# Attention by head pairs, with one gate unit per step

**Trace summary.** How to read it: one execution, slowest core, us unless ns; L and a number is a source line. 1 busy time by engine, 2 the same in 40 slices (tenths; PEclk the granted TensorE clock), 3 DMA queues, 4 the chain that set the end, 5 groups by cost and what they waited for, 6 DMA issues and landing times.

```text
span 1092.4 us, 14268 instructions
## 1 busy us (share of the span) xinstructions
PE 1048.2 (96%) x5545; PEld 852.8 (78%) x5545; DVE 412.4 (38%) x570; ACT 371.2 (34%) x605; POOL 168.5 (15%) x238
## 2 busy tenths in 40 slices
PE   6999999999999999999999999899999999999995
PEld 5788878877978878777777787778888888888884
DVE  5368524413511510233333353443443343422225
ACT  5444332511421221333333442354433443311113
POOL 5347323422411200301010130000000000000000
PEclk9999969957956965999999999899999999999998
DMA  7333101000000001422232222223333333222211
GB/s 202 95 88 87 30 1 39 21 1 29 30 1 29 30 1 48 135 68 57 67 128 63 63 97 84 71 77 96 97 98 96 93 102 101 97 86 96 96 58 77
DMA packets 113696, 77.44 MB, mean 71 GB/s; under 512 B 6681, under 2 KB 101970, under 8 KB 113650
## 3 DMA queue, kind: packets, MB, share of 16 engines
q1 hardware_dynamic: 113458, 76.77, 23.2%
q0 software_dynamic: 192, 0.02, 0.0%
HBM read 72.58 MB, written 4.19 MB: 70 GB/s over the span
## 4 chain that ended last, share of the span: by engine, by line
PE 93%; DVE 3%; ACT 2%; issue 1%; DMA 1%; SPq 0%; ACTq 0%; DVEq 0%
PE PS L1395 23%; PE PS L1397 21%; PE PS L1396 21%; PE PS L1545 3%; PE PS L1547 3%; PE PS L1517 2%; PE PS L1713 2%; PE PS L1583 2%; PE PS L1478 2%; PE PS L1586 1%; PE PS L1731 1%; PE PS L1596 1%; PE PS L1632 1%; PE PS L1605 1%; PE PS L1635 1%
## 5 line engine op out<-in xcount | busy, mean ns | idle before, releaser
L1023 DVE TENSOR_TENSOR w_lo<-wraw,w_hi 128x1024 fp32r<-128x1024 f32 (+1 forms) x125 | 155.3, 1243 | 368.9 <-ACT w_hi L708 368.9
L1395 PE MATMUL PS<-hT_hi,w_hi 128*128 128x512 f32 (+1 forms) x664 | 276.2, 416 | 4.4 <-DVE hT_lo L1047 2.6
L1397 PE MATMUL PS<-hT_hi,w_lo 128*128 128x512 f32 (+1 forms) x664 | 265.5, 400 | 0.0
L1396 PE MATMUL PS<-hT_lo,w_hi 128*128 128x512 f32 (+1 forms) x664 | 265.5, 400 | 0.0
L708 ACT ACTIVATE w_hi<-wraw 128x1024 fp32r<-128x1024 f32 (+1 forms) x125 | 131.8, 1054 | 282.5 <-PE PS L1397 281.4
L1395 PEld LDWEIGHTS PS<-hT_hi,w_hi 128*128 128x128 f32 (+1 forms) x664 | 127.5, 192 | 50.9 <-issue 21.9
L1397 PEld LDWEIGHTS PS<-hT_hi,w_lo 128*128 128x128 f32 (+1 forms) x664 | 128.1, 193 | 29.2
L1396 PEld LDWEIGHTS PS<-hT_lo,w_hi 128*128 128x128 f32 (+1 forms) x664 | 128.2, 193 | 24.4 <-issue 0.2
L1395 PE MATMUL PS<-act_hi,w_hi 128*128 (+1 forms) x176 | 69.9, 397 | 0.2 <-DVE prod L1357 0.2
L1397 PE MATMUL PS<-act_hi,w_lo 128*128 (+1 forms) x176 | 69.8, 396 | 0.0
L1396 PE MATMUL PS<-act_lo,w_hi 128*128 (+1 forms) x176 | 69.8, 396 | 0.0
(11 more groups left out here) (260 smaller groups left out, 1446.4 us busy)
## 6 DMA issues: line engine op xcount, KB each, us to landing
wraw<-in_w_ffn_in_dram SPq DMA_DIRECT2D x88, 256.0 KB, 3.1
wraw<-in_w_in_dram SPq DMA_DIRECT2D x82, 256.0 KB, 3.2
wraw<-in_w_ffn_out_dram SPq DMA_DIRECT2D x44, 256.0 KB, 2.7
wraw<-in_w_o_dram SPq DMA_DIRECT2D x16, 256.0 KB, 2.8
xt<-in_x_dram SPq DMA_DIRECT2D x4, 512.0 KB, 5.0
qk_scratch<-stage SPq DMA_DIRECT2D x8, 256.0 KB, 2.7
qkT<-qk_scratch SPq DMA_DIRECT2D x4, 512.0 KB, 5.6
x<-in_x_dram SPq DMA_DIRECT2D x4, 512.0 KB, 6.2
```

Source lines behind the costliest of these rows:

```text
L1023: dve.tensor_tensor(w_lo[:, q, 0:n], wraw[:, s, 0:n], w_hi[:, q, 0:n].bitcast(F32), ALU.subtract)\
L1395: pe.matmul(out_, a_hi, b_hi, start=start, stop=False)
L1396: pe.matmul(out_, a_hi, b_lo, start=False, stop=False)
L1397: return pe.matmul(out_, a_lo, b_hi, start=False, stop=stop)
```

**Timings so far.**

| what | value |
|---|---|
| median of 3 runs | 1099.86 us (1093.89 to 1102.18) |
| span of the profiled execution | 1092.4 us |
| TensorE matmul busy | 1048.2 us, 96% |
| VectorE busy | 412.4 us, 38% |
| ScalarE busy | 371.2 us, 34% |
| chain that ended last, share of TensorE | 93% |
| mean granted TensorE clock | 0.926 |
| attention stage in the profile | from 462.7 us to about 607 us |
| granted clock from 460 to 610 us | 1.00 in every stretch of it |
| half a gate unit, 12 matmuls | 519.72 to 522.59 us |
| output transposes (16 matmuls) | 2.5 us busy, 1.4 us of waiting before them |
| copy of a gate unit out of PSUM | 684 ns mean, 16 times |

**Computes.**

```python
proj = rms_norm(x, norm_mix_g) @ w_in      # [recurrence inputs | q | k | v | gate_a | gate_b]
y_a  = rwkv7_time_mix(...) @ w_up_a        # recurrence over the positions
s    = q @ k.T / 8 - slope[h] * (t_q - t_k)           # -inf where t_k > t_q
y_b  = concat_h(softmax(s) @ v) @ w_up_b
x    = x + (sigmoid(gate_a) * y_a + sigmoid(gate_b) * y_b) @ w_o
x    = x + (silu(g) * u) @ w_ffn_out       # g, u = rms_norm(x, norm_ffn_g) @ w_ffn_in
out  = rms_norm(x, norm_final_g)
```

**Patch.** The loop now goes over 16 steps m (4 head pairs p by 4 query tiles t), and each step takes both heads e of the pair and one whole gate unit. The two score matmuls of a step read different halves of the rows and write different banks. VectorE multiplies the probabilities by the reciprocal sum ahead of their transposes. V becomes the stationary operand, and its product lands transposed in one bank for the pair, so the scaling and the transposes of the output go away. All gate units use bank 0.

```diff
 # GpSimd
-                pool.wait_ge(sc_ready, TT * (h - 1))
+                pool.wait_ge(sc_ready, 2 * TT * (h // 2))
 # ScalarE
-            for p in range(NP_):
-                for k in range(8 * p, 8 * p + 8):
-                    probs(k // TT, k % TT)
-                    if k >= 1:
-                        probs_T(k - 1)
-                    if k % 2:
-                        split_hi(U_GATE + k // 2 + 2, U_GATE + k // 2 + 2)
-                    if k % 8 == 3 and p:
-                        ob_hi(p - 1)
+            def probs(m):
+                n = P * (m % TT + 1)
+                for e in range(2):
+                    act.wait_ge(sc_ready, 2 * m + e + 1)
+                    if m >= 2:
+                        act.wait_ge(pT_mm, 2 * (m - 2) + e + 1)
+                        act.wait_ge(rrec_ready, m - 1)
+                    act.activation(Pr[:, m % 2, e, 0:n], sc[:, m % 2, e, 0:n], ACT.Exp, bias=nmax[:, m % 2, e:e + 1],
+                                   scale=-1.0, accum_out=rsum[:, m % 2, e:e + 1]).then_inc(exp_ready, 1)
+
+            def probs_T(m):
+                n = P * (m % TT + 1)
+                for e in range(2):
+                    act.wait_ge(pT_mm, 2 * m + e + 1)
+                    if m and e == 0:
+                        act.wait_ge(pv_mm, m)
+                    act.activation(PT[:, e].rearrange("p a b -> p (a b)")[:, 0:n], PS[:, 6 + e, 0:n], ACT.Copy)\
+                       .then_inc(PT_ready, 1)
+
+            probs(0)
+            for m in range(TT * NP_):
+                if m + 1 < TT * NP_:
+                    probs(m + 1)
+                probs_T(m)
+                split_hi(U_GATE + m + 2, U_GATE + m + 2)
+                if m % TT == TT - 1:
+                    ob_hi(m // TT)
 # VectorE
+            def weights(m):
+                n = P * (m % TT + 1)
+                dve.wait_ge(exp_ready, 2 * m + 2)
+                dve.reciprocal(rrec[:, m % 2, :], rsum[:, m % 2, :]).then_inc(rrec_ready, 1)
+                dve.wait_ge(rrec_ready, m + 1)
+                for e in range(2):
+                    dve.tensor_scalar(Pr[:, m % 2, e, 0:n], Pr[:, m % 2, e, 0:n], rrec[:, m % 2, e:e + 1], None, ALU.mult)\
+                       .then_inc(Pr_ready, 1)
-                    if t % 2:
-                        n_gate = (TT * h + t) // 2
-                        split_lo(U_GATE + n_gate + 2, U_GATE + n_gate + 2)
-                        dve.wait_ge(w_used, U_GATE + n_gate + 1)
-                        dve.tensor_copy(gates[:, n_gate // 2, n_gate % 2, :], PS[:, n_gate % 2, :])\
-                           .then_inc(gates_stored, 1)
+            score_bias(0)
+            weights(0)
+            for m in range(TT * NP_):
+                if m + 1 < TT * NP_:
+                    score_bias(m + 1)
+                split_lo(U_GATE + m + 2, U_GATE + m + 2)
+                if m + 1 < TT * NP_:
+                    weights(m + 1)
+                dve.wait_ge(w_used, U_GATE + m + 1)
+                dve.tensor_copy(gates[:, m // 2, m % 2, :], PS[:, 0, :]).then_inc(gates_stored, 1)
+                if m % TT == TT - 1:
+                    ob_lo(m // TT)
 # TensorE
+                for e in range(2):                       # attn_scores(m)
+                    r = slice(HD * e, HD * e + HD)
+                    pe.matmul(PS[:, 2 + 2 * (m % 2) + e, 0:P * (t + 1)], qkT[r, 2 * p, t * P:(t + 1) * P],
+                              qkT[r, 2 * p + 1, 0:P * (t + 1)], start=True, stop=True).then_inc(s_done, 1)
...
+                for j in range(t + 1):                   # values(m)
+                    for e in range(2):
+                        ins = pe.matmul(PS[HD * e:HD * e + HD, 1, t * P:(t + 1) * P],
+                                        V_b[:, j, (2 * p + e) * HD:(2 * p + e + 1) * HD], PT[:, e, j, :],
+                                        start=j == 0, stop=j == t)
...
+            def gate(n, half):
                 u = U_GATE + n
-                if k % 2 == 0:
+                if half == 0:
                     take(u)
-                    if n >= 2:
-                        pe.wait_ge(gates_stored, n - 1)
+                    if n:
+                        pe.wait_ge(gates_stored, n)
...
-                    ins = three(PS[:, n % 2, :], w_hi[:, q, w], w_lo[:, q, w], hT_hi[:, kt, :], hT_lo[:, kt, :],
+                    ins = three(PS[:, 0, :], w_hi[:, q, w], w_lo[:, q, w], hT_hi[:, kt, :], hT_lo[:, kt, :],
                                 kt == 0, kt == KD - 1)
...
             attn_scores(0)
-            for k in range(NK):
-                if k + 1 < NK:
-                    attn_scores(k + 1)
-                    gate(k + 1)
-                probs_T(k)
-                if k:
-                    values(k - 1)
-                if k % 8 == 2 and k > 8:
-                    out_T(k // 8 - 1)
+            for m in range(TT * NP_):
+                gate(m, 0)
+                if m + 1 < TT * NP_:
+                    attn_scores(m + 1)
+                probs_T(m)
+                gate(m, 1)
+                values(m)
```

More of the change, by code:

```diff
@@ L217, in build @@
         alibi = sb("alibi", [P, 2, T])
-        sc = sb("sc", [P, 2, T])
-        Pr = sb("Pr", [P, 2, T])
+        sc = sb("sc", [P, 2, 2, T])
+        Pr = sb("Pr", [P, 2, 2, T])
         PT = sb("PT", [P, 2, TT, P])
[L221 to L225, removed]
+        nmax = sb("nmax", [P, 2, 2])
+        rsum = sb("rsum", [P, 2, 2])
+        rrec = sb("rrec", [P, 2, 2])
         at[0] = mixed
@@ L340, in build @@
         sc_ready = sem("sc_ready")
+        exp_ready = sem("exp_ready")
         Pr_ready = sem("Pr_ready")
@@ L345, in build @@
         rrec_ready = sem("rrec_ready")
-        O_ready = sem("O_ready")
-        oT_mm = sem("oT_mm")
         obhi_ready = sem("obhi_ready")
-        obf_ready = sem("obf_ready")
         oblo_ready = sem("oblo_ready")
@@ L679, in _ @@
             link(pool.iota(dist[:].bitcast(mybir.dt.int32), pattern=[[-1, T]], base=T - P, channel_multiplier=1))
-            link(pool.tensor_copy(sc[:, 0, :], dist[:].bitcast(mybir.dt.int32)))
-            link(pool.affine_select(out=dist[:], in_=sc[:, 0, :], compare_op=ALU.is_ge, fill=BIG, base=T - P,
+            link(pool.tensor_copy(sc[:, 0, 0, :], dist[:].bitcast(mybir.dt.int32)))
+            link(pool.affine_select(out=dist[:], in_=sc[:, 0, 0, :], compare_op=ALU.is_ge, fill=BIG, base=T - P,
                                     pattern=[[-1, T]], channel_multiplier=1))
@@ L920, in _ @@
                 act.activation(V_b[:, t, :], PS[:, VB_BANK[t], :], ACT.Copy).then_inc(vb_ready, 1)
[L922 to L937, removed]
-            def ob_hi(p):
-                act.wait_ge(obf_ready, p + 1)
-                act.activation(obT_hi[:, p, :], obf[:], ACT.Copy).then_inc(obhi_ready, 1)
@@ L943, in _ @@
-            for p in range(NP_):
-                for k in range(8 * p, 8 * p + 8):
-                    probs(k // TT, k % TT)
-                    if k >= 1:
-                        probs_T(k - 1)
-                    if k % 2:
-                        split_hi(U_GATE + k // 2 + 2, U_GATE + k // 2 + 2)
-                    if k % 8 == 3 and p:
-                        ob_hi(p - 1)
-            probs_T(8 * NP_ - 1)
-            ob_hi(NP_ - 1)
+            def probs(m):
[7 more added lines that the diff above has]
+                                   scale=-1.0, accum_out=rsum[:, m % 2, e:e + 1]).then_inc(exp_ready, 1)
@@ new lines, in probs_T @@
+            def probs_T(m):
[6 more added lines that the diff above has]
+                       .then_inc(PT_ready, 1)
+            def ob_hi(p):
+                act.wait_ge(pv_mm, TT * (p + 1))
+                act.activation(obT_hi[:, p, :], PS[:, 1, :], ACT.Copy).then_inc(obhi_ready, 1)
@@ L1254, in _ @@
             dve.memset(ss[:, 0, 0:1], 0.0).then_inc(gmul_ready, 2)
[L1256 to L1276, removed]
+            def score_bias(m):
+                w = P * (m % TT + 1)
+                for e in range(2):
+                    dve.wait_ge(s_done, 2 * m + e + 1)
+                    dve.wait_ge(alibi_ready, 2 * (m // TT) + e + 1)
+                    if m >= 2:
+                        dve.wait_ge(exp_ready, 2 * (m - 2) + e + 1)
+                    dve.tensor_tensor_reduce(sc[:, m % 2, e, 0:w], PS[:, 2 + 2 * (m % 2) + e, 0:w],
+                                             alibi[:, e, T - w:T], 1.0, 3e38, ALU.add, ALU.min,
+                                             nmax[:, m % 2, e:e + 1]).then_inc(sc_ready, 1)
@@ L1278, in ob_lo @@
+            def weights(m):
[6 more added lines that the diff above has]
+                       .then_inc(Pr_ready, 1)
             def ob_lo(p):
                 dve.wait_ge(obhi_ready, p + 1)
-                dve.tensor_tensor(obT_lo[:, p, :], obf[:], obT_hi[:, p, :].bitcast(F32), ALU.subtract)\
+                dve.tensor_tensor(obT_lo[:, p, :], PS[:, 1, :], obT_hi[:, p, :].bitcast(F32), ALU.subtract)\
@@ L1303, in _ @@
-            attn_out(NH - 1)
-            ob_copy(NP_ - 1)
```

(79 more changed lines are left out.)

**Estimate beforehand.** TensorE was taken to bound the attention stage; despite 14 us saved, waits for one gate bank make it about 182 us, 38 us more, plus 10 us for the clock: 1148 us, range 1128 to 1182.

**After the run.** Change in run time: +5.3%.

The changed kernel takes 1157.24 us (median, 1153.7 to 1160.99) where the kernel before takes 1098.8 us (1093.89 to 1102.18) in the same comparison. The ratio is 1.053, with a 95% interval of 1.049 to 1.058: 58 us slower.

A forecast was written before the change was run, and what follows sets the result against it.

The forecast's parts named there:

- The wait: Attention stage, between gate units: TensorE waits for VectorE's copy of the one bank, 4.6 us from last matmul's start, not 0.23.
- the reciprocal and two multiplies: VectorE's normalisation ahead of the gate copy in the attention stage: estimated at 0.8 us, near 0.3 us each.
- A step without the clock's part: One of 16 attention steps: 6.9 us of scores, transposes and gate plus the 4.6 us wait, about 11.4 us.
- What the change saves: TensorE work in the attention stage: halved scores, no output transposes or wait behind them, some 14 us off the path.
- half of 23 us of scores: Attention score matmuls: two in different row halves, issued one after the other, run side by side, halving about 23 us.
- the output transposes with their wait: Attention stage: the output transposes and the wait behind them go away, part of the some 14 us saved.
- The clock: TensorE's granted clock drops in some steps after idle gaps of 2 to 3.5 us in the attention stage: 10 us added.
- a drop in every step: Case where TensorE's granted clock falls in all 16 attention steps: near 35 us instead of 10 us.
- The stage without the clock: Attention stage: sixteen steps with their tail take about 182 us, 38 us more than before.
- The way to the other side: Attention stage: copy held up less, value matmuls cover it, the saved 14 us show: 1085 us; chance of faster 0.03.

**Why the prediction was right.**

The main cause of the 58 us is that all gate projections now share one accumulator bank, and that VectorE empties it last in its queue. Given a second bank again, with the rest of the change kept, the kernel took 1080.9 us; with one bank but the copy moved ahead of the weight split and the normalisation in VectorE's queue, 1082.0 us. The changed kernel took 1157.2 us and the kernel before 1098.8 us (1097.1 us beside the two remedies). So either remedy takes away the whole slowdown, and the remainder of the change is a gain: with two banks the ratio to the kernel before is 0.987 (0.984 to 0.991), 16 us in the medians.

In the attention stage the parts add up: 146.8 us before, minus 17.9 us by the rest of the change (128.9 us with two gate banks), plus 49.8 us of waiting (178.7 us with one bank and TensorE kept busy in the wait), plus 20.4 us of lower clock, make 199.1 us. These terms are differences between runs and so must add up; that the waits read in the trace of the changed kernel sum to 49.4 us inside the stage confirms the second of them on its own.

Point by point:

- **The wait.** The prediction followed the chain end of gate unit, ScalarE's high half, VectorE's low half, normalisation, copy, next unit, and put 4.6 us on it. The trace has 4.14 to 4.54 us by the size of the tiles, 4.34 us in the mean, with 2.7 to 3.5 us of it idle. The terms were right: 0.77 us for the reciprocal and two multiplies of 256 columns where 0.8 us was estimated. A step without the clock's part was put at 11.4 us and takes 11.2 us (mean of 14 steps, 480.49 to 636.87 us, in the kernel whose gaps were filled with unneeded matmuls to hold the clock).
- **What the change saves.** Forecast at 14 us (its own terms, half of 23 us of scores and 3.9 us for the output transposes with their wait, add up to 15.4 us), measured at 17.9 us in the stage. The scores were sized right, nearly 12 us: one head alone takes as long as two together, and with 2.94 us for a head over the four tile sizes that is 11.8 us for four pairs; with the two heads' scores pulled apart the kernel lost 13 us. The term left out is the product with V. With V stationary and the two heads in alternate column halves, the largest pair of tiles takes 16 records in 1.03 us, where each head took 8 records in 0.93 us before; summed over the four tile sizes it is 2.79 us for a pair after 4.78 us, some 8 us in the stage. That this comes from column halves running side by side was not tested by a run of its own. Part of the saving is given back in the first gate unit, which runs for 3 us at a clock of 0.50 behind the longer wait for V and loses some 1.5 us.
- **The clock.** It was forecast as a mechanism and mis-sized: 10 us were added and 35 us named for a drop in every step. Measured are 20.4 us. Compared step by step with the kernel whose gaps were filled, 11 of 16 steps lost 1.4 to 2.8 us each and five none.
- **How near the sum came.** Part of that is luck, for errors cancelled. The stage without the clock was put at 182 us after 144 us, 38 us more; it was 178.7 us after 146.8 us, 32 us more, so 6 us too many. The clock had 10 us too few, and nobody forecast the 7 us outside the stage. So 1148 us stood against 1157 us.
- **The way to the other side**, that the value matmuls cover the copy and the savings show (1085 us), is what the kernel does once the copy is first in its queue: 1082 us. The forecast was right to reject it for the order that was written, because the weight split and the normalisation stand ahead of the copy in one queue.
- **What stays open.** The stage begins 5.6 us later, 1.0 us of it by the longer wait for V and the rest by a lower granted clock in the code ahead of it: in all six traces the time up to the stage, 462.7 to 471.1 us, multiplied by its mean granted clock is 390 to 391 us. What set the clock there no run separated. Executions of the kernel before alone go from 1088.5 us at a mean granted clock of 0.931 to 1102.3 us at 0.919, so differences of this size come without any change.

**What to carry to other kernels.**

When two accumulator banks become one, look up where the copy that empties it stands in the reader's queue, and what the operations ahead of it wait for: here the copy was ready while VectorE stood idle for 1.1 us, behind a split that needed ScalarE first, and then waited for the split and the normalisation as well. Put the operation that frees a resource of the critical engine ahead of work that only has to be ready a step later; that alone was worth 75 us. And count an idle gap on TensorE dearer than its length: 49.8 us of waiting took 20.4 us of clock with them.

**What the runs showed of the hardware.**

Equal gaps did not have equal effects on the clock. In the changed kernel, the first matmul behind a wait of 3.51 us ran slow at 534.38 and at full speed at 583.49, in the same place of two rounds of the same loop:

```profile
534.38 0.77 PE L1378 MATMUL PS<-hT_hi,w_hi 128*128 128x512 f32 x1 [3.51 <-DVE gates L1286]
```

```profile
583.49 0.47 PE L1378 MATMUL PS<-hT_hi,w_hi 128*128 128x512 f32 x1 [3.51 <-DVE gates L1286]
```

A shorter one of 2.73 us came before a slow start at 520.96 and before a fast one at 572.83. So what a gap of this length costs can't be told from its length. The steps that begin at 572.83 and 583.49 lost nothing.

Nor does a first matmul at full speed show that the clock was kept. At 546.95, behind 3.43 us of idle time, the unit starts at full speed; then the clock falls while TensorE is busy, and the step loses 1.6 us (windows of 1 us as above):

```profile
546.00:547.00 1.00, 0.05 (x1) 1.00 0.38 34
547.00:548.00 1.00, 1.00 (x4) 0.76 1.00 295
548.00:549.00 1.00, 1.00 (x4) 0.50 0.66 196
...
550.00:551.00 1.00, 1.00 (x4) 0.54 0.00 0
551.00:552.00 1.00, 1.00 (x7) 1.00 0.00 0
```

Seven of the 11 steps that lost time begin like this. The single wait ahead of the stage shows the same: 2.82 us of idle time for V were followed by a clock of 0.50 in the first gate unit, in the changed kernel and in the four built from it; 1.78 us left it at 1.00 in the kernel before. Idle times up to 1.0 us in each step, as in the kernel with filled gaps, left the clock at 1.00 from 480 us to 600 us. Only the two levels were seen in windows of 1 us that hold no change, 0.50 and 1.00, which are the two that the Trainium skill, "TensorE: Matmul & The Clock Gate", section "What's actually happening", gives for the clock gate.
